# Finer operand waits, earlier pooling weights, in-place LayerNorm and earlier Toeplitz reads in a gated decoder layer

**Profiler page.** How to read it: one execution, slowest core, us unless ns; L and a number is a source line. 1 busy time by engine, 2 the same in 40 slices (tenths; PEclk the granted TensorE clock), 3 DMA queues, 4 the chain that set the end, 5 groups by cost and what they waited for, 6 DMA issues and landing times.

```text
span 1709.6 us, 23865 instructions; the slowest of 8 cores (1693.4 to 1709.6 us)
## 1 busy us (share of the span) xinstructions
PE 1507.8 (88%) x9258; PEld 858.0 (50%) x9258; DVE 699.5 (41%) x951; ACT 472.4 (28%) x688; POOL 92.7 (5%) x135
## 2 busy tenths in 40 slices
PE   0799999899855888889998888999999999999994
PEld 0566666344422345565654345444566666444453
DVE  1123336352202134677236647623652124351255
ACT  0011112342101035446112634611342101321124
POOL 1011000000000000000000000000000000000000
PEclk9999999999977899999999999999999999999998
DMA  9899878367394857656454875555568455466422
GB/s 189 150 149 198 176 178 184 70 152 151 62 185 96 149 118 210 186 154 142 101 106 105 203 193 168 112 135 111 120 148 168 86 106 116 99 152 122 85 78 96
DMA packets 93632, 235.37 MB, mean 138 GB/s; under 512 B 7712, under 2 KB 31008, under 8 KB 92576
## 3 DMA queue, kind: packets, MB, share of 16 engines
q0 software_dynamic: 34736, 124.10, 43.4%
q1 hardware_dynamic: 58784, 109.74, 19.8%
HBM read 308.03 MB, written 48.50 MB: 209 GB/s over the span
## 4 chain that ended last, share of the span: by engine, by line
PE 77%; DMA 12%; DVE 5%; issue 3%; ACT 3%; SPq 1%; DVEq 0%; ACTq 0%; POOL 0%; POOLq 0%
PE ps L350 72%; PE ps L740 4%; DMA XS<-tp_dr 3%; DMA VB<-x_a 3%; DMA ring<-ffn_w_out 2%; DVE VB L322 2%; DMA ring<-w_ada 1%; DMA xr2a<-XS 1%; DMA xr1b<-XS 1%; ACT L315 1%; DVE R L319 1%; DMA XS<-xr1b 1%; ACT rstd_sb L315 1%; DVE hA L319 1%; ACT scr L315 1%
## 5 line engine op out<-in xcount | busy, mean ns | idle before, releaser
L350 PE MATMUL ps<-hA,ring 128*128 128x348 bf16 x3072 | 468.7, 312 | 19.0 <-DVE hA L319 7.3
L350 PE MATMUL ps<-hB,ring 128*128 128x512 bf16 x2048 | 455.9, 383 | 22.0 <-ACT scr L315 10.2
L350 PE MATMUL ps<-R,ring 128*128 128x348 bf16 (+3 forms) x2378 | 410.2, 333 | 60.5 <-DMA ring<-ffn_w_out 43.5
L350 PEld LDWEIGHTS ps<-hA,ring 128*128 128x128 bf16 x3072 | 298.4, 98 | 183.1 <-issue 22.3
L350 PEld LDWEIGHTS ps<-R,ring 128*128 128x128 bf16 x2378 | 228.8, 98 | 238.3 <-issue 78.6
L350 PEld LDWEIGHTS ps<-hB,ring 128*128 128x128 bf16 x2048 | 201.0, 99 | 266.9 <-issue 34.9
L319 DVE TENSOR_TENSOR R<-ps,scr 128x1024 bf16<-128x1024 f32 (+2 forms) x112 | 128.7, 1155 | 473.6 <-PE ps L350 412.3
L315 ACT ACTIVATE scr<-ps 128x1044 f32<-128x1044 f32 (+1 forms) x136 | 140.2, 1031 | 628.2 <-PE ps L350 628.1
L315 ACT ACTIVATE scr<-VB 128x1044 f32<-128x1044 f32 (+3 forms) x56 | 51.9, 927 | 384.7 <-DVE VB L322 181.3
L322 DVE SCALAR_TENSOR_TENSOR VB<-ps,modT,XS 128x1024 f32<-128x1024 f32 (+4 forms) x56 | 55.0, 982 | 159.9 <-PE ps L350 152.4
L740 PE MATMUL ps<-VS,XS 128*128 128x256 bf16 x576 | 72.6, 288 | 22.3 <-DMA XS<-tp_dr 20.7
(11 more groups left out here) (119 smaller groups left out, 719.8 us busy)
## 6 DMA issues: line engine op xcount, KB each, us to landing
ring<-ffn_w_in POOLq DMA_DIRECT2D x44, 1024.0 KB, 10.7
ring<-w_in POOLq DMA_DIRECT2D x20, 1024.0 KB, 11.2
ring<-ffn_w_out POOLq DMA_DIRECT2D x29, 704.0 KB, 11.9
ring<-w_ada POOLq DMA_DIRECT2D x18, 1024.0 KB, 17.9
XS<-tp_dr SPq DMA_DIRECT2D x64, 288.0 KB, 4.4
tp_dr<-VS SPq DMA_DIRECT2D x32, 288.0 KB, 13.1
XS<-x_b SPq DMA_DIRECT2D x16, 512.0 KB, 9.6
VB<-x_a SPq DMA_DIRECT2D x4, 1044.0 KB, 32.4
```

What stands on the lines that cost most here:

```text
L350: ins = e.matmul(o, lt, rhs(k)[:, c0:c0 + n], start=(k == 0), stop=(k == nk - 1))
```

**Old kernel.**

- time, median of 3 runs: 1713.92 us (1708.08 to 1714.05)
- profiled execution: 1711.1 us, span of its slowest core 1709.6 us
- TensorE (PE) busy: 1507.8 us, 88%
- VectorE, ScalarE, GpSimd busy: 41%, 28%, 5%
- weight queue (software), other queue (hardware): 43.4% and 19.8% of the 16 DMA engines' span
- granted TensorE clock, mean: 0.962 to 0.967 over the cores

**Computes.**

```python
mod = (silu(c) @ w_ada + b_ada)              # 9 vectors of D = 1024
h = x * (1 + sc1) + sh1
x = layer_norm(ALPHA * x + 0.5 * gt1 * swiglu(h, ffn1_w_in, ffn1_w_out))     # hidden 2816
h = x * (1 + sc2) + sh2
a, bg, u_pool, gate_a, gate_b = split(h @ w_in)                              # 5 x 1024
conv = causal_depthwise_conv(a * sigmoid(bg), conv_prev, conv_w) + conv_b    # width 31
y_a = silu(layer_norm(conv)) @ w_conv_out
pooled = trailing_means(u_pool, windows=(2, 4, 8, 16)) - u_pool
y_b = (grouped(pooled, pool_w) * pool_scale) @ w_pool_out
m = (sigmoid(gate_a) * y_a + sigmoid(gate_b) * y_b) @ w_out
x = layer_norm(ALPHA * x + gt2 * m)
h = x * (1 + sc3) + sh3
x = layer_norm(ALPHA * x + 0.5 * gt3 * swiglu(h, ffn2_w_in, ffn2_w_out))
```

**Patch.** Matmul groups are listed per operand slice, so each slice has a wait of its own; each weight block is loaded as two halves. The pooling matrix and the first pooling-output half are loaded during FFN 1's input projection of b into their own part of VS, the second half into another part, and folded pieces are written out one by one. Conditioning blocks 10 to 17 move to earlier hooks. The sums for LayerNorm follow the next residual instead of their own. LayerNorm output stays in VB and is written out from there. Five Toeplitz tiles are read during the GLU stage. The two GLU products swap banks, and the pooling product takes its slices in the order in which they are made.

```diff
...
         def P3(ap, g):
             return ap.rearrange("p (t n) -> p t n", n=g.NB)
 
-        def mm(outs, lhs, rhs, nk, wsl, rsrc):
-            def fn(e):
-                ins = None
-                for k in range(nk):
-                    lt = lhs(k)
+        def mm(outs, lhs, rhs, nk, order=None):
+            order = list(range(nk)) if order is None else list(order)
+            for i, k in enumerate(order):
+                lt, rt = lhs(k), rhs(k)
+
+                def fn(e, i=i, lt=lt, rt=rt):
+                    ins = None
                     for o, c0, n in outs:
-                        ins = e.matmul(o, lt, rhs(k)[:, c0:c0 + n], start=(k == 0), stop=(k == nk - 1))
-                return ins
-            S.add("pe", fn, reads=[wsl] + rsrc, writes=[o for o, _, _ in outs])
+                        ins = e.matmul(o, lt, rt[:, c0:c0 + n], start=(i == 0), stop=(i == nk - 1))
+                    return ins
+                S.add("pe", fn, reads=[lt] + [rt[:, c0:c0 + n] for _, c0, n in outs], writes=[o for o, _, _ in outs])
 
         def bank(b, g):
             return [(ps[:, 3 * b + i, 0:n], c0, n) for i, (c0, n) in enumerate(g.tiles)]
...
         def wblock(src, n=SLOT, key=()):
             s = rctr[0] % NSLOT
             rctr[0] += 1
-            dst = ring[:, s, 0:n]
-            dma("pool", "w%d" % s, [(dst, src)], list(key), [dst], max_dma_last_dim=8192)
+            m = (n // 256) * 128
+            for h, (a, z) in enumerate(((0, m), (m, n))):
+                dst = ring[:, s, a:z]
+                dma("pool", "w%d%d" % (s, h), [(dst, src[:, a:z])], list(key), [dst], max_dma_last_dim=8192)
             return s
 
         def sl(s, kn, cw):
...
                 S.add("dve", lambda e: e.tensor_scalar_mul(out=o, in0=o, scalar1=1.0 / w), reads=[o], writes=[o])
 
         def fold_loads():
-            o = XS[:, 0:2, :].rearrange("p s n -> p (s n)")[:, 0:2048]
+            o = VS[:, FO:FO + SLOT].bitcast(F32)
             dma("sp", "s_pw", [(o, pool_w[:, :])], [], [o])
+
+        def fold_scale():
+            o = VS[:, FO:FO + SLOT].bitcast(F32)
             for i in range(8):
                 f = 0.5 if i < 2 else 1.0
                 tsc(poolw[:, i // 2, i % 2, :], o[:, i * 256:(i + 1) * 256], pv("pscale", i), f, ALU.mult, ALU.mult)
 
+        def fold_src(half):
+            o = 0 if half else FO
+            return VS[:, o:o + SLOT]
+
         def fold_weight(half):
-            o = VS[:, 0:SLOT]
-            dma("pool", "s_wp", [(o, w_po[half])], [], [o], max_dma_last_dim=8192)
-
-        def fold_step(half, c):
-            wsrc = VS[:, 0:SLOT].rearrange("p (k n) -> p k n", n=512)
-            dst = VS[:, SLOT:2 * SLOT].rearrange("p (k n) -> p k n", n=512)
+            dma("pool", "s_wp%d" % half, [(fold_src(half), w_po[half])], [], [fold_src(half)], max_dma_last_dim=8192)
+
+        def fold_step(n):
+            half, c = divmod(n, KC)
+            wsrc = fold_src(half).rearrange("p (k n) -> p k n", n=512)
+            dst = mean_sb[:, 0:1024].bitcast(BF16)[:, (n % 4) * 512:(n % 4) * 512 + 512]
             gi, ic = divmod(c, 2)
             bk = ps[:, 6 + c % 2, :]
 
...
             if not sums:
                 act(hh[:, oc, r0:r0 + n], v, AF.Copy)
                 act(h_t["a"][:, oc, r0:r0 + n], v, AF.Square)
                 return
+            flush_sums()
             sq = scr[oc % 2][:, r0:r0 + n]
             act(sq, v, AF.Square)
-            if first:
-                held_first[0] = (v, sq)
-                return
-            for i, a in ((0, v), (1, sq)):
-                acc = lnsum(g, i, r0, n)
-                src = held_first[0][i] if held_first[0] is not None else acc
-                dst = hh[:, i, r0:r0 + n] if last else acc
-                tt(dst, src, a, ALU.add)
-            held_first[0] = None
+
+            def later():
+                if first:
+                    held_first[0] = (v, sq)
+                    return
+                for i, a in ((0, v), (1, sq)):
+                    acc = lnsum(g, i, r0, n)
+                    src = held_first[0][i] if held_first[0] is not None else acc
+                    dst = hh[:, i, r0:r0 + n] if last else acc
+                    tt(dst, src, a, ALU.add)
+                held_first[0] = None
+            pend.append(later)
+            if last:
+                flush_sums()
 
         held_first = [None]
+        pend = []
+
+        def flush_sums():
+            while pend:
+                pend.pop(0)()
...
-                        x = XS[:, c % 3, 0:g.W]
-                        xs[c] = x
-                        act(x, v, AF.Identity, bias=pv(bname, c))
-                        dma("sp", "xo%d" % (c % 3), [(dst[c], x)], [x], [dk(dname, c)])
-                        h_main(g, c, x, mod, "act")
+                        xs[c] = v
+                        act(v, v, AF.Identity, bias=pv(bname, c))
+                        dma("sp", "xo%d" % c, [(dst[c], v)], [v], [dk(dname, c)])
+                        h_main(g, c, v, mod, "act")
...
+            def tload(gi):
+                if gi < NG:
+                    o = toep[:, gi % NTOEP, :]
+                    dma("sp", "tl%d" % (gi % NTOEP), [(o, tp_dr[gi])], [dk("tp_dr", gi)], [o])
+
             ws = {}
             for c in range(KC):
                 if c % 4 == 0:
-                    ws[1] = wblock(w_in[2 + c // 4])
-                    ws[0] = wblock(w_in[c // 4])
+                    ws[0] = wblock(w_in[2 + c // 4])
+                    ws[1] = wblock(w_in[c // 4])
                 o = (c % 4) * 128
                 z = scr[c % 2][:, 0:g.W]
-                for b in (1, 0):
+                for b in (0, 1):
                     v = sl(ws[b], KC, 512)
-                    mm(bank(b, g), lambda k, v=v, o=o: v[:, k, o:o + 128], hrhs, KC, ring[:, ws[b], :], rs)
-                    if b == 1:
-                        act(P3(z, g), pb(1, g), AF.Sigmoid)
+                    mm(bank(b, g), lambda k, v=v, o=o: v[:, k, o:o + 128], hrhs, KC)
+                    if b == 0:
+                        act(P3(z, g), pb(0, g), AF.Sigmoid)
                         if c > 0:
                             bg.step(1)
...
                     glu_read(c - 1)
+                if 2 <= c < 2 + NTOEP:
+                    tload(c - 2)
                 bg.step(1)
...
                 consts_early()
             if j >= 2 and j % 2 == 0 and j <= 12:
                 ada_block(4 + (j - 2) // 2)
+            if j in (15, 19):
+                ada_block(10 + (j - 15) // 4)
             if j >= 6:
                 build_toep(2 * (j - 6))
                 build_toep(2 * (j - 6) + 1)
...
 
         def hook_f1out_a(oc):
             next(h0b, None)
+            if oc == 0:
+                next(h0b, None)
             sample_conv_state(scv, oc)
+            if oc in (1, 4):
+                ada_block(12 + oc // 4)
 
         ffn_out(GA, 0, 2, lambda oc: chunk(VB, GA, oc), hook_f1out_a)
         spl = sample_loads(spoolT, 240)
+        fold_loads()
         bg.add(gen_ln(GA, "ln1_g", "ln1_b", 3, xr_d["a", 1], "xr1a"))
 
         def hook_f1in_b(j):
             bg.step(1)
-            if j in (13, 15, 17, 19):
-                ada_block(10 + (j - 13) // 2)
+            if j in (4, 9, 14, 19):
+                ada_block(14 + (j - 4) // 5)
+            if j == 5:
+                fold_scale()
+            if j == 7:
+                fold_weight(0)
             if j >= 14:
                 sample_pool_state(spl, j - 14)
 
         ffn_in(GB, 0, hook_f1in_b)
         bg.drain()
-        fold_loads()
-        fold_weight(0)
         feed = Feed(GB, x_d["b"], "x_b", list(range(KC)))
         feed.fill()
 
         def hook_f1out_b(oc):
-            if oc % 2 == 0:
-                ada_block(14 + oc // 2)
-            half = oc // 4
-            fold_step(half, 2 * (oc % 4))
-            fold_step(half, 2 * (oc % 4) + 1)
-            if oc == 3:
+            if oc == 1:
                 fold_weight(1)
+            for n in ((0, 1), (2, 3), (4, 5), (6, 7), (8, 9, 10), (11, 12, 13), (14, 15), ())[oc]:
+                fold_step(n)
 
         ffn_out(GB, 0, 2, feeder(feed), hook_f1out_b)
         bg.add(gen_ln(GB, "ln1_g", "ln1_b", 3, xr_d["b", 1], "xr1b"))
...
```

More of the change, by code:

```diff
@@ L32 @@
 NTOEP = 5
+FO = 4352
 PV = {n: i for i, n in enumerate(
@@ L533, in fold_step @@
             S.add("pe", fn, reads=[poolw[:, gi, :, :], wsrc[:, 2 * gi:2 * gi + 2, :]], writes=[bk])
-            act(dst[:, c, :], bk, AF.Copy)
-            if c == KC - 1:
-                dma("sp", "s_wo%d" % half, [(wp_dr[half], VS[:, SLOT:2 * SLOT])], [VS[:, SLOT:2 * SLOT]], [dk("wp_dr", half)])
+            act(dst, bk, AF.Copy)
+            dma("sp", "s_wo%d" % (n % 4), [(wp_dr[half][:, c * 512:(c + 1) * 512], dst)], [dst], [("wp_dr", 0, 1, n, n + 1)])
         def shift_state():
@@ L542, in ffn_in @@
             hh = h_t[g.name]
-            rs = [hh[:, k, :] for k in range(KC)]
             for blk in range(FC // 2):
@@ L550, in ffn_in @@
```

(67 more changed lines are left out.)

**Outcome.** The edit saved 5.2% of the run time.

The changed kernel takes 1621.68 us (median of 4 runs, 1619.98 to 1627.72) against 1711.28 us of the kernel before beside it (median of 4): 89.6 us less, a ratio of 0.9483 (95% interval 0.945 to 0.9516). In some executions the cores of one die run several per cent longer at a lower granted clock; four such (the kernel before once, 1830.33 us, the run with coarse waits once, 1770.38, and the run with the sums at once twice, 1731.59 and 1793.65) are left out of all times and ratios here. The profiled execution took 1627.72 us; its slowest core, core 0, has a span of 1626.2 us.

Page of the changed kernel, part 1, first line: busy us, share of the span, instructions.

What follows compares the result with a forecast made beforehand. The prediction took the kernel as bound by TensorE, busy 88% of the span, with idle time to win. Gains of 53 + 22 + 6 + 8 less 8 made 81 us, so 1633 us, 8 times in 10 between 1605 and 1665.

Steps and rivals of the forecast that it cites:

- The stage: FFN 1's output projection of b: without waits for output weights and shared banks, 148 us becomes about 95, gaining 53.
- The price: FFN 1 of group a: conditioning blocks move in where DMA engines are already 0.80 busy, charged 8 us.
- the free tile: Weight queue: the change gives the pooling-output load a free tile and issues it earlier; part of the 53 us gain.
- GLU stages: Both mixers: in-place LayerNorm output and early Toeplitz loads gain about 11 us per mixer, 22 together.
- Mixer output projections: With the LayerNorm sums put off, mixer a's stage loses some 4 us and mixer b's some 2, together 6.
- Slice waits elsewhere: FFN projections start before their last operand arrives: an estimated 8 us over all stages.
- The way to the other side: Signals for every slice break TensorE's pipelining: 7% on 1,500 us, 105 us lost, about 1738 us; chance of slower 0.05.

Runs made afterwards that it cites:

- the run with coarse waits: Changed kernel with each matmul group listed as one operation again, waiting for all operands and signalling once: 1655.97 us, ratio 0.9639 to the kernel before.
- the run with the sums at once: Changed kernel with an output block's LayerNorm sums done at once, behind its own residual: 1631.57 and 1635.76 us, ratios 0.949 and 0.952.

**Why the prediction was right, and which of its terms were not.**

The prediction said 1633 us by a sum of 53 + 22 + 6 + 8 gained and 8 lost; 1621.68 was measured, inside its range of 1605 to 1665. The main cause is the one it named: in FFN 1's output projection of b the weight queue no longer stands at a load that cannot start yet. That stage fell from 150.7 us to 88.2, 62.5 of the 84 us that the median core gained. For the whole kernel, though, slice waits are worth as much as the new placement of loads: with every matmul group waiting for all its operands again the kernel loses 27 us, with the pooling loads and conditioning blocks both put back 28, each uncertain by 7 to 9.

- **The stage, 53 us forecast, 62.5 measured.** The forecast said that the pooling-output load, waiting for its target, holds up the output weights behind it in the queue. This is shown: with the pooling loads alone put back, the queue stands 42 and 53 us at them again, TensorE waits 31.8 us for output weights, and the stage takes 115.4 us. With pooling loads and conditioning blocks both put back it takes 136.3. So the placement is worth 48 us here. The other 14 stay gained without it, in a kernel that keeps the slice waits, the weight halves and the writing of folded pieces one by one; which of these makes them wasn't tried. The size was short because the forecast put the stage at about TensorE's own work in it, 95.92 us at a granted clock of 0.81; with the conditioning matmuls elsewhere and the clock at 1.00 this work is 83.20 us. As a whole the placement is worth 28 us of the 89.6, since other stages pay for it.
- **The price, 8 us forecast, 16 measured.** The forecast charged 8 us for conditioning blocks that move into FFN 1 of a. Its output projection took 7.1 us longer: conditioning loads in an already full stretch delayed the sample state, on which VectorE and then TensorE waited, 13.6 us on the slowest core. That the charge fits is luck: with the conditioning blocks alone put back the stage takes 78.5 us instead of 90.7, so their move costs 12.2 there, and part of it is hidden because a wait of 4.85 us at the stage's end is gone. The step that failed is the free tile that the forecast gave to the pooling-output load. This tile holds the pooling matrix until it has been scaled, so the load waits in its new place too and holds the queue for 36 us; TensorE waits 9.5 us for the input weights behind it, and the input projection of b grew by 9.0 us, for which the sum had no term. With the pooling loads put back it is 157.3 instead of 167.7.
- **GLU stages, 22 us forecast, 13.9 measured,** of which copying the LayerNorm output and reading the Toeplitz tiles late again takes back only 5.0. The forecast was that TensorE is rid of its wait for ScalarE and of that for the first Toeplitz tile. Its waits for ScalarE of 5.10 us in mixer a and 5.75 in mixer b are indeed gone. The step that failed is that nothing else would hold TensorE then. VectorE now waits for GLU rows on their way to DRAM, 20.2 us in all on core 0, and TensorE waits for VectorE in mixer b for 1.31, 3.81 and 1.76 us; with the copy and the late reads put back VectorE does not wait for these rows. Nor do five early tiles end the wait for tiles. The sync queue issues the sixth behind the last read-back of GLU rows, and that read waits until the last GLU rows have landed in DRAM. The sync queue's timeline in mixer a of the changed kernel, and its chain of waits (start, us, what):

```profile
633.67 10.41 SPq L304 DMA_DIRECT2D VS<-glu_dr  x2
644.23 1.83 SPq L304 DMA_DIRECT2D XS<-tp_dr  x4
```

```profile
632.41 11.17 DMA glu_dr<-R
...
644.23 4.05 DMA XS<-tp_dr
...
648.63 1.44 PE ps L769 x8
```

  Before, the wait was for the first tiles themselves, 11.06 us in the chain. It went from one transfer to the next in the same queue. TensorE itself waits 3.3 us there and 4.9 at the same place in mixer b; the other two of its four waits for tiles, 3.1 and 2.6 us, come at the end of each convolution. What made the other 9 us of the gain wasn't isolated.
- **Mixer output projections, 6 us forecast, 15.9 measured.** The forecast gave the gain to the deferred sums, and read it from a stretch of 29 us that holds only 146 of the 192 matmuls of mixer a's stage, which took 39.6 us. The sums are worth 1.2 on top of the rest: with the sums done at once the stage takes 29.6 us against 28.4. Slice waits make 3.1 of it, and all 4.7 of mixer b's. For the rest of mixer a's gain, 6.9 us, the swapped banks are left, which the forecast passed over: a product that begins on the bank freed first does not wait for the last residual, a wait of 5.27 us before. This is by elimination; the swap was not run alone, and without it the deferred sums might be worth more.
- **Slice waits elsewhere, 8 us forecast, 9.1 measured** in the stages up to the first FFN matmul, FFN 1's input projection of a and those of FFN 2. The term stood for all stages, and there it is short by a factor of three: with every group waiting for all its operands again the kernel loses 27 us, 5.0 and 6.2 of them in the first two of these stages.
- **The way to the other side, 105 us lost by signals for every slice,** did not occur; its 7% came from no row. The number of TensorE matmuls that signal rises from 437 to 3055, and the output projection of FFN 2 for a takes 78.4 us in both kernels. The Trainium skill, "TensorE: Matmul & The Clock Gate", section "The cost: per-tile semaphore tail", says of small matmuls packed as tiles into one array that their increments serialize, at about 26 ns each; if that held for the matmuls here, which are not packed, an estimate from that page would be 0.6 us for the 22 slices of an output block and 4.6 us for eight blocks. This trace doesn't show it: the difference is 0.0 us, with each slice's signal among matmuls that last longer.

So the total was nearly right in part by luck, because errors cancelled: the stage and the mixer output projections came out 9.5 and 9.9 us above the forecast, the GLU stages 8.1 below it, and the price 8.1 higher.

**What to carry to other kernels.**

In a queue that issues in order, look for the load that must wait for its target and ask what stands behind it: its wait is paid by the next consumer, and moving the load moves the wait unless the target is free where it goes. Listing operands by slice was cheap here and paid at nearly every stage that starts on fresh data; look also at which accumulator bank a stage begins on. When an engine is freed of a wait, ask which engine or transfer it will wait for next. Put parts back one at a time and together, and judge by stage lengths over all cores, since a gain in one stage is partly paid in another.

**What the runs showed of the hardware.**

Signals from TensorE at seven times the rate cost no matmul time: 44 matmuls of 128x512 took 9.50 us before and after. Traffic of one queue slows the other: with conditioning blocks added to the loads issued by GpSimd in FFN 1 of a, the Toeplitz writes issued by the sync engine landed in 16.1 us instead of 13.5 (medians on core 0), and the sample state there in 21.5 us instead of 17.9. The Trainium skill, "DMA: Bandwidth & Descriptors", section "Issuing engines are not separate DMA queues", says that transfers of all issuing engines run on the same 16 engines and interleave; this trace fits it. The clock is the smaller part of an idle stretch's price: in FFN 1's output projection of b it was granted at 0.81, between its two levels of 1.2 and 2.4 GHz, where TensorE had waited in two long stretches, and at 1.00, the upper level, once they were gone; TensorE's busy time over the whole span fell by 13.4 us (1507.8 to 1494.4) for the same 9258 matmuls, of 83.4 us by which the span of the slowest core fell.
